# Up products: the 256-column matmul of the low weights issued one bank later than its 512-column partner

**Profile.** How to read it: one execution, slowest core, us unless ns; L and a number is a source line. 1 busy time by engine, 2 the same in 40 slices (tenths; PEclk the granted TensorE clock), 3 DMA queues, 4 the chain that set the end, 5 groups by cost and what they waited for, 6 DMA issues and landing times.

```text
span 2818.0 us, 38907 instructions
## 1 busy us (share of the span) xinstructions
PE 2718.0 (96%) x14799; PEld 2338.9 (83%) x14799; DVE 1809.7 (64%) x2009; ACT 1295.5 (46%) x1556; POOL 291.9 (10%) x161
## 2 busy tenths in 40 slices
PE   4899999999989999999997999999999999999998
PEld 4798888788788888888886989878888888888887
DVE  7976779689965556555566444656666654666655
ACT  2356554334444444444444444635555533555454
POOL 2010121100001100001000000100113110131100
PEclk8899999999999999999998999999999999999999
DMA  9975646598945557755567554445555565555553
GB/s 373 347 267 192 217 146 224 191 342 294 337 135 193 184 204 254 244 188 180 192 238 243 167 165 151 152 153 176 183 190 194 179 199 188 189 183 186 187 196 133
DMA packets 299522, 588.70 MB, mean 209 GB/s; under 512 B 12282, under 2 KB 19438, under 8 KB 298510
## 3 DMA queue, kind: packets, MB, share of 16 engines
q1 hardware_dynamic: 292816, 577.84, 60.2%
q10 hardware_dynamic: 6590, 9.27, 1.0%
HBM read 584.98 MB, written 2.10 MB: 208 GB/s over the span
## 4 chain that ended last, share of the span: by engine, by line
PE 89%; DVE 6%; issue 2%; ACT 1%; DMA 1%; POOL 0%; SPq 0%; DVEq 0%; POOLq 0%; ACTq 0%; PEldq 0%
PE psum L782 13%; PE psum L786 13%; PE psum L784 13%; PE bank L975 12%; PE psum L975 11%; PE bank L978 6%; PE psum L978 6%; PE psum L793 2%; PE psum L797 2%; PE psum L795 2%; DVE ada_acc L866 2%; PE bank L948 1%; DVE w_lo L740 1%; DVE mod_acc L651 1%; PE bank L2596 1%
## 5 line engine op out<-in xcount | busy, mean ns | idle before, releaser
L740 DVE TENSOR_TENSOR w_lo<-raw,w_hi 128x1024 fp32r<-128x1024 f32 x912 | 1161.1, 1290 | 831.0 <-ACT w_hi L728 821.0
L728 ACT ACTIVATE w_hi<-raw 128x1024 fp32r<-128x1024 f32 x912 | 953.2, 1054 | 1271.2 <-PE psum L786 575.9
L975 PE MATMUL psum<-h_both,w_hi 128*128 128x512 f32 x1408 | 494.8, 395 | 0.7 <-DVE x L2364 0.7
L975 PE MATMUL bank<-h_both,w_hi 128*128 128x512 f32 x1408 | 493.4, 394 | 0.0
L978 PE MATMUL bank<-h_both,w_lo 128*128 128x256 f32 x1408 | 394.8, 280 | 0.0
L978 PE MATMUL psum<-h_both,w_lo 128*128 128x256 f32 x1408 | 394.7, 280 | 0.0
L782 PE MATMUL psum<-w_hi,h_both 128*128 128x512 f32 x880 | 346.5, 394 | 4.1 <-DVE w_lo L740 1.5
L786 PE MATMUL psum<-w_hi,h_both 128*128 128x512 f32 x880 | 342.8, 389 | 0.0
L784 PE MATMUL psum<-w_lo,h_both 128*128 128x512 f32 x880 | 342.6, 389 | 0.0
L975 PEld LDWEIGHTS psum<-h_both,w_hi 128*128 128x128 f32 x1408 | 263.9, 187 | 62.3 <-DVE x L2364 1.1
L975 PEld LDWEIGHTS bank<-h_both,w_hi 128*128 128x128 f32 x1408 | 263.9, 187 | 61.5
(11 more groups left out here) (361 smaller groups left out, 3173.4 us busy)
## 6 DMA issues: line engine op xcount, KB each, us to landing
raw<-in_w_in_dram SPq DMA_DIRECT2D x120, 1024.0 KB, 5.1
raw<-in_w_ffn_in_dram SPq DMA_DIRECT2D x88, 1024.0 KB, 5.0
raw<-in_w_ffn_up_dram SPq DMA_DIRECT2D x88, 1024.0 KB, 5.1
raw<-in_w_ada_dram SPq DMA_DIRECT2D x64, 1024.0 KB, 5.1
raw<-in_w_ffn_out_dram SPq DMA_DIRECT2D x44, 1024.0 KB, 5.2
raw<-in_w_ffn_down_dram SPq DMA_DIRECT2D x44, 1024.0 KB, 5.1
ada_raw<-in_w_ada_dram SPq DMA_DIRECT2D x64, 512.0 KB, 8.4
raw<-in_w_out_dram SPq DMA_DIRECT2D x32, 1024.0 KB, 5.2
```

Of the source, the lines that this page charges most:

```text
L728: nc.scalar.activation(w_hi[:, slot, :, 0:ncol], raw[:, rs, 2 * h:2 * h + 2, 0:ncol], ACT.Copy).then_inc(split_hi, inc)
L740: nc.vector.tensor_tensor(w_lo[:, slot, :, 0:ncol], raw[:, rs, 2 * h:2 * h + 2, 0:ncol], w_hi[:, slot, :, 0:ncol].bitcast(F32), ALU.subtra ...
L975: pe.matmul(region[:, f, :].rearrange("p (s t) -> p s t", s=2), w_hi[:, slot, kk, cols_], h_both[:, :, k, :], start=first, stop=False, ski ...
```

**Timings so far.**

| what | value |
|---|---|
| time, median of 3 | 2819.76 us (2814.05 to 2823.84) |
| the profiled execution: its own time | 2819.68 us |
| its span in the trace | 2818.0 us |
| TensorE busy | 2718.0 us, 96% of the span, 14799 matmuls |
| VectorE busy | 1809.7 us, 64% |
| ScalarE busy | 1295.5 us, 46% |
| matmuls of line 975 (high weights, 512 columns) | 2816, busy 494.8 + 493.4 us |
| matmuls of line 978 (low weights, 256 columns) | 2816, busy 394.8 + 394.7 us |
| mean duration of one of line 975 / one of line 978 | 394 to 395 ns / 280 ns |

**Task.**

```python
D_MODEL, SEQ, FFN_HIDDEN, D_FF = 2048, 256, 5632, 5632
...
        gu = h @ w_ffn_in[l]                       # first block
        g_ffn, u_ffn = jnp.split(gu, 2, axis=-1)
        y = (jax.nn.silu(g_ffn) * u_ffn) @ w_ffn_out[l]
...
        u = causal_depthwise_conv(h @ w_ffn_up[i], w_ffn_conv[i], b_ffn_conv[i])   # second block
        u_gate, u_val = jnp.split(u, 2, axis=-1)
        x = x + (jax.nn.gelu(u_gate) * u_val) @ w_ffn_down[i]
```

**Change tried.** Before, each pair (512-column high, 256-column low) of a block f is issued together. After, the low matmul of a pair is issued behind the high matmul of the next pair in the list (kk, f); the first two matmuls of a half unit are both high and the last two both low. The matmuls, their operands, their number and what they write are the same.

```diff
--- before.py
+++ after.py
@@ -966,16 +966,19 @@
             def half(idx, fs):
                 _, slot, inc, m, *_ = ph.half(i, idx)
                 pe.wait_ge(split_lo, 8 + m + 1)
-                for kk in range(2):
-                    k = ph.halves[idx][3] + kk
-                    first = idx == start and kk == 0
-                    last = idx == stop - 1 and kk == 1
-                    for f in fs:
-                        cols_ = slice(f * P, (f + 1) * P)
+                units = [(kk, f) for kk in range(2) for f in fs]
+                for n in range(len(units) + 1):
+                    if n < len(units):
+                        kk, f = units[n]
+                        first = idx == start and kk == 0
                         pe.matmul(region[:, f, :].rearrange("p (s t) -> p s t", s=2),
-                                  w_hi[:, slot, kk, cols_], h_both[:, :, k, :], start=first, stop=False,
-                                  skip_group_check=True)
-                        mm = pe.matmul(region[:, f, TOK:], w_lo[:, slot, kk, cols_], h_both[:, 0, k, :],
+                                  w_hi[:, slot, kk, f * P:(f + 1) * P], h_both[:, :, ph.halves[idx][3] + kk, :],
+                                  start=first, stop=False, skip_group_check=True)
+                    if n:
+                        kk, f = units[n - 1]
+                        last = idx == stop - 1 and kk == 1
+                        mm = pe.matmul(region[:, f, TOK:], w_lo[:, slot, kk, f * P:(f + 1) * P],
+                                       h_both[:, 0, ph.halves[idx][3] + kk, :],
                                        start=False, stop=last, skip_group_check=True)
                 if 3 in fs:
                     mm.then_inc(w_used, inc)
```

**Forecast.** TensorE was taken to set the time in the up products, so only spacing between matmul starts could matter: 2819.8 us less about 0.6 us gives 2819 us, range 2810 to 2828 us, chance 0.82 for within 0.3%.

**Outcome.** The edit hardly moved the run time (+0.26%).

The kernel with the change takes 2826.53 us (median of 13 runs, 2825.95 to 2827.81); the kernel before, run beside it, 2819.02 us (13 runs, 2814.05 to 2824.67). The ratio is 1.0026, with a 95% interval of 1.0019 to 1.0033: slower by about 7.5 us. The profiled execution took 2827.49 us, and its span is 2825.8 us, 7.8 us more than the 2818.0 us of before.

The account below looks back on a forecast made before the run.

Parts of the forecast that it names:

- Changing the bank removes nothing: Up products: a pair with one bank change costs as much as one with practically none; 2816 pairs times 0.2 ns, 0.6 us.
- The strongest way to the faster side: Up products: the high-to-low step pays about 3 ns for the shared bank, 9 us in all, giving 2811 us; chance 0.11.
- The 346.5 ns of 26 pairs is the pair of the up products: Up products from 899.90 to 908.91: 26 pairs at 346.5 ns each, matched by the sum 226.7 plus 120.0, 346.7 ns.
- Slower would need a cost of two equal sizes in a row, and no row shows one: Half units of the up products: equal neighbours would have to cost, at one place in eight pairs; no size; chance 0.07.
- Weight supply, waits and clock: Up products: TensorE busy all 60 us at full clock, no wait moved, w_used unchanged, weight splitters with slack; no time change.

**Why the prediction was right in its range and wrong in its direction.**

It forecast 2819 us, no difference, on the ground that changing the bank costs and saves nothing. The time came out at 2826.53 us, within 2810 to 2828 us, but the ratio of 1.0026 (1.0019 to 1.0033) is a real loss that it didn't foresee. That the range held is luck: no term of its sum leads up to 2828 us.

**The main cause.** The change breaks the strict alternation of 512-column and 256-column matmuls, and with it a repeating spacing of starts, 230 and 117 ns, that TensorE held through whole stages of the kernel before. There are four up stages, and a half unit in them is eight pairs of one 512-column and one 256-column matmul. The first and third stages went from 346.7 to 352.6 ns per pair: 1472 pairs x 5.9 ns = 8.7 us. The second and fourth stages had run at 353.3 ns already and came down to 352.6 ns, which gives 0.9 us back. The net is the 7.8 us between the spans. With the change's order of sizes but each low matmul in the bank of the high one just before it, the kernel took 2826.66 us; with different banks but sizes strictly alternating it took 2819.02 us, at 346.9 ns per pair in the first stage. So the order of sizes is the cause, and the banks are not.

**"Changing the bank removes nothing": right.** That argument added the spacing of 512-column matmuls in the down products (226.7 ns) and of 256-column ones in the transposed products (120.0 ns), which write the same columns of one bank, and found the pair of the up products, 346.7 ns. The kernel with different banks and strictly alternating sizes took 1.0001 of the time before (0.9992 to 1.0010). The strongest way to the faster side, that the step from high to low pays about 3 ns for the shared bank, falls with it: nothing was won.

On the size of this spacing, the Trainium skill, "TensorE: Matmul & The Clock Gate", section "Wait — 56ns, not 53.3ns?", gives the columns over 2.4 GHz plus about 2.5 ns, so an estimate of 215.8 and 109.2 ns for these two sizes. The trace has 226.7 and 120.0 ns; the measurement decides, and these matmuls of split float32 factors have some 13 ns on top of the columns. By that rule a pair would cost 325 ns whatever the order; the runs show 346.7, 350.5 and 353.3 ns for different orders and stages.

**"The 346.5 ns of 26 pairs is the pair of the up products": the step that failed first.** Nine us out of one stage were taken for all four. The second stage of the same trace holds 1021 matmuls in 180 us, 353.3 ns per pair, with the same instructions in the same order and TensorE never idle. A second piece would have shown that the spacing of this stream isn't the sum of two fixed costs but one of at least two rhythms, and that the first stage had something to lose.

**"Slower would need a cost of two equal sizes in a row, and no row shows one": the step that failed on the outcome.** The right place was named, and dismissed because no row of before has it. The cost isn't local. In a kernel with the order of the change in one half unit of eight only, the strictly alternating pairs behind such a half unit cost 353.3 ns where those ahead of it cost 346.6 ns. The forecast thought of a price per occurrence; what such a place does is set the rhythm of everything until the next disturbance. In the same kernel the other accumulations begin with shorter pieces in that order, and the six half units behind those ran at 2773 ns each, so the place can switch either way.

**Weight supply, waits and clock: right.** In the pieces of all four stages TensorE is busy for the whole time before and after, at a granted clock of 1.00, while VectorE works 55% to 67% of it and ScalarE 43% to 52%. No wait came or went.

**What stays open.** What inside TensorE makes the two rhythms isn't shown. The trace has starts and modelled ends of matmuls, and the row of a weight load begins 2 to 5 ns behind the start of the matmul before it in both rhythms, so it doesn't tell either. What chooses between them is shown in part. The fourth stage of before ran at 353.3 ns per pair; in one execution of the kernel with different banks and strictly alternating sizes it ran at 346.7 ns. Both came out of the same pause of 0.73 us, a wait for VectorE, one with a first step of 342 ns and the other of 335 ns. The heads of the first and third stages point the same way. In these two kernels the strictly alternating matmuls start there 20 times behind small transposing matmuls: where the first step was 312 to 315 ns, 15 times, the pairs that followed cost 346.7 ns, and where it was 316 ns (four times) or 310 ns (once), 353.3 ns. So the moment of the restart seems to decide, to a nanosecond or so, and no run here set it on purpose. One such stage is worth 4.3 us (640 pairs x 6.7 ns) or, for the longer first and third, 4.9 us. That agrees with the 32 times of the kernel before: 27 lie between 2817.8 and 2820.5 us, three at 2814.1 to 2816.0 us and two at 2824.4 and 2824.7 us. Those executions weren't profiled, so this reading of the spread is an inference. The changed kernel, whose rhythm is set anew in every half unit, spreads over less than 2 us, though the kernel with its order of sizes and the old pairing of banks spreads over 3.7 us.

**What to carry to other kernels.**

Before pricing a reordering of a stream that TensorE issues without a pause, count matmuls over equal lengths in several stages of the trace, not in one: here the same instructions cost 346.7 ns a pair in one stage and 353.3 ns in the next. Where matmuls of two sizes alternate, a place with two of one size can change the spacing of those that follow it until the next break, so its price isn't that of the place. Make the two parts of such a change (the order of sizes, the banks) separately, since one edit hid both, and look at the single times as well as at their median: a spread in steps of 4 to 5 us fits stages that run in one of two ways, though the outlying executions here weren't profiled.

**What the runs showed of the hardware that wasn't expected.**

- A stream of the same alternating 512-column and 256-column matmuls, with no wait in it, ran at one of two paces in repeating steps: 346.7 ns per pair (230, 117 ns, or in other stretches 231, 112, 233, 117 ns) or 353.3 ns per pair (240, 120, 236, 114, 232, 118 ns). They are 1.9% apart, and each held for a whole stage of over 200 us, at the same granted clock of 1.00.
- A pause of 0.73 us could change the rhythm or leave it. In the fourth stage 342 ns from the first start behind it to the next led back into 353.3 ns per pair, and 335 ns led from there into 346.7 ns per pair, with the same alternation of sizes. Behind small transposing matmuls first steps of 312 to 315 ns led into 346.7 ns per pair (15 times), 316 ns (four times) and 310 ns (once) into 353.3 ns.
- Four high and four low matmuls in groups cost 350.9 and 350.5 ns per pair in the first two stages, more than the sum of the two sizes run alone (346.7 ns).
- Whether neighbours write one bank or different banks made no difference that 11 runs could show: ratio 1.0001, 0.9992 to 1.0010.
